# Memory attention with tokens on partitions for query products and value sums, and two DMA transposes a unit

## The chip, the cores and the metric

The kernel runs on the 8 cores of one Trainium2 chip. Each core computes 2 of the 16 sequences with the same program and no exchange. The time is the device time of the slowest core in microseconds. A profiled execution also gives the span of each core and the clock granted to its TensorE.

## The reference, cut to what matters

One layer: RMSNorm, one wide input projection, three gated branches (short convolution, forgetting attention, attention into 256 memory tokens), merge, output projection, residual, then a SwiGLU feed-forward. SEQ is 2048, D_MODEL 1024. The branch that the change touches has 4 heads of width 256:

```python
def memory_cross_attention(q, mem_n, w_mem_kv, q_g, k_g):
    b, s = q.shape[0], q.shape[1]
    kv = mem_n @ w_mem_kv
    k = kv[..., :XA_WIDTH].reshape(b, -1, XA_HEADS, XA_HEAD_DIM)
    v = kv[..., XA_WIDTH:].reshape(b, -1, XA_HEADS, XA_HEAD_DIM)
    q = rms_norm(q, q_g)
    k = rms_norm(k, k_g)
    logits = jnp.einsum('bshd,bmhd->bhsm', q, k,
                        preferred_element_type=jnp.float32) / math.sqrt(XA_HEAD_DIM)
    p = jax.nn.softmax(logits, axis=-1).astype(v.dtype)
    return jnp.einsum('bhsm,bmhd->bshd', p, v).reshape(b, s, XA_WIDTH)
```

Its result goes through `w_br_xa`, is multiplied by a sigmoid gate and added to the other branches.

## The kernel before

The whole order of work is one list of steps, written out by hand (`order_all`), which each engine's program walks, taking the steps that are its own. A step waits by semaphores for what it reads and for the buffer it writes. `take` gives buffers (PSUM banks, `tmp`, `pb` and so on) in the order of the list, and notes in `before` which step frees each. The matrices are bf16, PSUM is f32. Weights come in chunks of 512 KB in bf16 on chip (POOL's DMA, L893), each loaded when its place is free. SP's queue carries the loads and stores of x, and the DMA transposes, in the order of the list.

A batch runs through: norm, value products, forgetting attention (`order_fox`) with convolution work between, then three merges of 32 chunks. A merge chunk (`order_merge`) is 8 matmuls of 512 columns for a gate (`gate`), a sigmoid on ScalarE (`gsig`, L1216), 8 for a projection (`proj`), and a product and a sum on VectorE (`gmul`, L1390; `madd`, L1397). The memory's keys and values (`order_mem`: `mk`, `mv`) are woven into the merge of the convolution branch, and so are the first query products.

The memory attention (`order_xa`) goes through 16 units a batch, a unit being one head `hx` and one tile `T` of 512 tokens. For a unit:

- `mm` of kind `xq` (L1004): 2 x 8 matmuls with a weight block of 128x128 stationary and 512 tokens moving. The result has features on partitions. `sq` (L1176) squares it.
- `ss` (L915): two matmuls with ones sum the squares over partitions, `rln` (L1190) and `rs` (L1200) make the reciprocal root as a full 128x512 tile, `kqn` (L1360) multiplies the products by it and by the gain into `xq_tile`.
- `xqk` (L915): scores with memory tokens on partitions, two banks of two matmuls of 512; `xexp` (L1235) takes exponentials into `pb`.
- `xl` (L915): two matmuls with ones sum the exponentials; `xlln` (L1241) and `xlrec` (L1245) give the reciprocal as a full tile.
- `xpv` (L915): four matmuls of 512, value columns stationary, features on partitions; `yxa` (L1447) multiplies by the reciprocal into `yc_v`, from which `proj` reads.

In chunk n the list has the products of unit n, the scores of unit n-1, the sums and outputs of unit n-2, and then the norm of unit n. The last chunks of the attention alternate with the first ones of the `xa` merge. A trace row named `L915` is the helper `group`, L1004 the loop of `mm`, L1369 and L1375 the same pair of steps (reciprocal, product) of the forgetting attention as the change adds here, L1135 and L1197 norms of other stages, L824 and L832 the existing DMA transposes (128x1024 for norms, 128x512 for the forgetting attention's outputs).

Of the kernel before, what the change touches and what calls it, by code (L numbers as in the profile page):

```python
# [8 lines left out]
F32 = mybir.dt.float32  # L9
# [199 lines left out]
def order_mem(b):  # L209
# [92 lines left out]
def order_all():  # L302
    chunks = []
    for b in range(NB):
# [27 lines left out]
def build_program():  # L332
# [175 lines left out]
    XA_RING = ("X", (4, 5, 6, 7))  # L508

    def first_slot(k):  # L510
        return k[2] == 0 and k[-1] == 0

    begun = set()
    for step in steps:
        kind, k = step
        if kind in ("part", "mm"):
            if k not in begun:

                ring = mm_ring["mk"] if k[0] == "xq" and first_slot(k) else mm_ring.get(k[0], ("P", (0, 1, 2, 3)))
# [3 lines left out]
        elif kind == "ss":  # L523
            ring = {"kq": ("S", (0, 1, 2)), "mk": ("mss", (6,)), "xq": ("mss", (6,)) if first_slot(k) else XA_RING}[k[0]]
# [11 lines left out]
        elif kind == "xqk":  # L536
            take(step, "bank", next_of(*XA_RING), ("xexp", k))
        elif kind == "xpv":
            take(step, "bank", next_of(*XA_RING), ("yxa", k))
        elif kind == "xl":  # L540
            take(step, "bank", next_of(*XA_RING), ("xlln", k))
# [13 lines left out]
        elif kind == "xn":  # L555
            take(step, "xnb", next_of("xnb", (0, 1)), ("dtr" if turned_by_dma(k) else "tr", k))
        elif kind == "sq":
            end = ("ss", k[:-1]) if k[0] == "mk" else ("ss", (k[0], k[1], k[2], k[4])) if k[0] == "xq" else ("ss", k)
            take(step, "sq", next_of("sq", (0, 1)), end)
        elif kind == "rln":  # L560
            end = k if k[0] == "kq" else k[:3] + (1,) + k[3:]
            if k[0] != "kq" or k[3] == 1:
                take(step, "tmp", next_of("tmp01", (0, 1)), ("kqn", end))
        elif kind == "xlln":
            take(step, "tmp", next_of("tmp23", (2, 3)), ("yxa", k + (1,)))
# [14 lines left out]
        elif kind == "xexp":  # L580
            take(step, "pb", next_of("pb", range(4)), ("xpv", k[:3] + (1,)))
# [6 lines left out]
    for kind, k in steps:  # L588
        if kind == "dtr":
            s = place[("xn", k)]  # L590
            dtr_count[s] += 16
            dtr_value[k] = (s, dtr_count[s])

# [27 lines left out]
    with ExitStack() as es:  # L621
# [9 lines left out]
        sem = {kind: semaphore("s_" + kind) for kind in per_kind if kind not in ("part", "xload", "yload", "x1st", "ost", "dtr", "ytr")}  # L631
        s_dtr = [semaphore(f"dtr{i}") for i in range(2)]
        s_ytr = [semaphore(f"dyt{i}") for i in range(2)]
        s_w = {p: semaphore(f"dw{p[0]}{p[1]}") for ps_ in W_PLACES for p in ps_}
# [15 lines left out]

        def transposed(i):
# [13 lines left out]
        aT_v = VYC[:, 0:NF * 1024].rearrange("p (a b) -> p a b", a=NF)  # L665
        memT_v = VYC[:, 0:2048].rearrange("p (a b) -> p a b", a=KC)
# [17 lines left out]
        cols = sb("cols", [128, 39], F32)  # L684
# [9 lines left out]
        xa_V = Q1[:].rearrange("p (a b) -> p a b", a=2)  # L694
# [38 lines left out]

        def chunk_tile(c):
# [19 lines left out]
        def xq_tile(hx):  # L754
            c0 = 8192 + (hx % 2) * 4096
            return VYC[:, c0:c0 + 4096].rearrange("p (a b) -> p a b", a=2)
# [24 lines left out]
        def sync_program(e):  # L781
# [3 lines left out]
            for step in steps:  # L785
                kind, k = step
                if kind == "xload":
# [16 lines left out]
                    if s >= 3:  # L804

                        e.wait_ge(*at("xpv", (b, 3, 3, 1)))
# [745 lines left out]
```

## Time and profile before

| | |
|---|---|
| runs before, us | 2935.07, 3147.76, 3274.93 (median 3147.76) |
| the profiled execution's own time, us | 2941.61 |
| its span, slowest core, us | 2940.1 (cores 2927.4 to 2940.1) |
| granted TensorE clock, mean of a core | 0.998 to 0.999 |
| TensorE, ScalarE, VectorE busy | 98%, 44%, 34% |
| memory attention, first and second batch | about 764 to 868 us and 2214 to 2319 us of the span |

Busy time of an engine is the time in which an instruction of it runs. Matmuls are pipelined: each shows about 0.38 us with 512 columns while the next begins 0.216 us after it, so paces are read from starts, not from lengths. A chain of waits follows the work that ended last back to what released each step.

### The profile page before, as it was taken

How to read it: one execution, taken by the hardware profiler on the slowest of the kernel's cores; microseconds unless marked ns; L12 is line 12 of the kernel's file. 1: busy time of each engine (PE TensorE's matmuls, PEld its weight loads, DVE VectorE, ACT ScalarE, POOL GpSimd, SP SyncE). 2: the span in 40 equal slices, each digit the busy share in tenths (PEclk: the TensorE clock that was granted, in tenths of full speed). 3: DMA queues.
4: the chain of work that ended last, by engine and by line, in shares of the span. 5: the costliest groups of instructions: out<-in, count | busy, mean ns of one | idle time of the engine just before them, and what ended most of it. 6: DMA issues, size and time to landing. Idle time of an engine off the chain costs nothing.

```text
span 2940.1 us, 46040 instructions; the slowest of 8 cores (2927.4 to 2940.1 us)
## 1 busy us (share of the span) xinstructions
PE 2890.3 (98%) x15938; PEld 1407.3 (48%) x15938; DVE 1006.1 (34%) x1658; ACT 1279.3 (44%) x2194; POOL 207.0 (7%) x298
## 2 busy tenths in 40 slices
PE   6999999999999999999999999999999999999999
PEld 3555555444444444444445555554544444444444
DVE  3344444233343422122213444442334444221211
ACT  5577776233561432134116777751426514320110
POOL 1211000001000001000000000000010000000000
PEclk9999999999999999999999999999999999999999
DMA  7999502547323645685552312223552226444222
GB/s 167 95 120 125 68 14 32 74 65 83 37 32 44 200 116 144 166 196 128 139 95 31 47 25 33 34 37 47 85 65 30 51 41 222 120 132 163 98 81 100
DMA packets 272767, 262.88 MB, mean 89 GB/s; under 512 B 78330, under 2 KB 225440, under 8 KB 272544
## 3 DMA queue, kind: packets, MB, share of 16 engines
q0 software_dynamic: 169312, 153.65, 33.1%
q1 hardware_dynamic: 102304, 105.93, 14.2%
q8 instruction: 136, 2.23, 0.3%
q14 instruction: 87, 0.71, 0.1%
q10 hardware_dynamic: 928, 0.35, 0.0%
HBM read 293.99 MB, written 50.86 MB: 117 GB/s over the span
## 4 chain that ended last, share of the span: by engine, by line
PE 94%; ACT 2%; issue 2%; DMA 1%; DVE 1%; ACTq 0%; POOL 0%; DVEq 0%; POOLq 0%
PE bank L1004 76%; PE bank_tr L1004 6%; PE bank L1080 4%; PE bank L1064 4%; PE bank L915 3%; DMA W<-w_br_conv 1%; DMA W<-w_in 1%; PE bank_tr L915 1%; PE bank_tr L1031 1%; PE bank L1068 0%; ACT sq L1176 0%; ACT pb L1210 0%; PE bank L1019 0%; ACT tmp L1200 0%; DVE tmp L1432 0%
## 5 line engine op out<-in xcount | busy, mean ns | idle before, releaser
L1004 PE MATMUL bank<-R,W 128*128 128x512 bf16 x4400 | 1036.6, 380 | 3.3 <-DVE VYC L1465 3.3
L1004 PEld LDWEIGHTS bank<-R,W 128*128 128x128 bf16 x4400 | 425.1, 98 | 485.5 <-issue 6.1
L1210 ACT ACTIVATE pb<-bank,bias_all,key_scale 128x512 bf16<-128x512 f32 (+3 forms) x640 | 440.5, 712 | 170.4 <-PE bank L1064 103.7
L1004 PE MATMUL bank<-VYC,W 128*128 128x512 bf16 (+1 forms) x1600 | 363.0, 370 | 1.5 <-DMA W<-w_br_conv 1.3
L1004 PE MATMUL bank<-R,VYC 128*128 128x512 bf16 x1472 | 328.6, 379 | 0.0
L1250 ACT ACTIVATE tmp<-bank 128x512 f32<-128x512 f32 x176 | 104.9, 597 | 466.0 <-PE bank L1004 465.8
L1216 ACT ACTIVATE tmp<-bank 128x512 f32<-128x512 f32 x192 | 114.5, 597 | 439.9 <-PE bank L1004 439.7
L1465 DVE TENSOR_TENSOR VYC<-bank,tmp 128x512 bf16<-128x512 f32 x176 | 121.2, 691 | 458.1 <-PE bank L1004 389.5
L1004 PEld LDWEIGHTS bank<-VYC,W 128*128 128x128 bf16 x1600 | 156.2, 98 | 179.1 <-issue 4.2
L1080 PE MATMUL bank<-VYC,pb 128*128 128x129 bf16 x2176 | 229.2, 220 | 7.0 <-DVE tmp L1375 4.4
L1080 PEld LDWEIGHTS bank<-VYC,pb 128*128 128x128 bf16 x2176 | 171.5, 98 | 133.8 <-issue 8.8
L1004 PE MATMUL bank<-W,R 128*128 128x512 bf16 x960 | 222.6, 385 | 7.4 <-DMA W<-w_in 7.3
L1004 PEld LDWEIGHTS bank<-R,VYC 128*128 128x128 bf16 x1472 | 144.2, 98 | 174.3 <-issue 1.1
L1064 PE MATMUL bank<-R 128*128 128x512 bf16 (+3 forms) x640 | 217.1, 348 | 0.8 <-ACT tmp L1190 0.8
L1004 PE MATMUL bank<-W,VYC 128*128 128x512 bf16 x832 | 194.3, 379 | 0.0
L1004 PE MATMUL bank<-R 128*128 128x512 bf16 x696 | 173.8, 379 | 0.0
L1390 DVE TENSOR_TENSOR tmp<-bank,tmp 128x512 f32<-128x512 f32 x128 | 88.5, 691 | 248.8 <-PE bank L1004 237.6
L1004 PE MATMUL bank<-VYC 128*128 128x512 bf16 x640 | 151.2, 379 | 0.0
L1004 PEld LDWEIGHTS bank<-W,R 128*128 128x128 bf16 x960 | 92.4, 99 | 114.1 <-issue 15.0
L1004 PE MATMUL bank_tr<-R,W 128*128 128x512 bf16 x528 | 135.1, 379 | 0.0
L1176 ACT ACTIVATE sq<-bank 128x512 bf16<-128x512 f32 (+1 forms) x167 | 96.3, 577 | 81.1 <-PE bank L1004 79.1
L893 POOL DMA_DIRECT2D W<-w_in x63 | 56.6, 903 | 1024.4 <-PE bank L1004 898.2
(136 smaller groups left out, 2419.0 us busy)
## 6 DMA issues: line engine op xcount, KB each, us to landing
W<-w_in POOLq DMA_DIRECT2D x63, 512.0 KB, 9.4
xt<-x SPq DMA_DIRECT2D x52, 512.0 KB, 6.3
Q<-out SPq DMA_DIRECT2D x64, 256.0 KB, 3.5
out<-Q SPq DMA_DIRECT2D x64, 256.0 KB, 2.6
VYC<-w_fg POOLq DMA_DIRECT2D x24, 512.0 KB, 6.7
W<-w_fo POOLq DMA_DIRECT2D x24, 512.0 KB, 4.6
W<-w_fu POOLq DMA_DIRECT2D x22, 512.0 KB, 5.8
VYC<-w_fu POOLq DMA_DIRECT2D x22, 512.0 KB, 4.2
```

Source lines behind the costliest of these rows:

```text
L893: nc.gpsimd.dma_start(out=to, in_=src).then_inc(s_w[w_place[c]], 16)
L915: m = nc.tensor.matmul(out, lhsT=l, rhs=r, start=(i == 0), stop=(i == n - 1))
L1004: m = nc.tensor.matmul(out, lhsT=l, rhs=r, start=(i == 0), stop=(i == len(pairs) - 1))
L1031: m = nc.tensor.transpose(out=bank_tr[:, kc, :], in_=xn[:, kc * 128:(kc + 1) * 128], identity=ident_bf[:])
L1064: m = nc.tensor.matmul(s[:, c0:512], lhsT=kq_tile(b, 0, h)[:, j * 128:(j + 1) * 128], rhs=kq_tile(b, 1, h)[:, qb * 512 + c0:(qb + 1) * 512 ...
L1080: m = nc.tensor.matmul(o_block(q), lhsT=p[:, q * 128:(q + 1) * 128], rhs=V_tile(h, j), start=(j == 0 and q % 2 == 0), stop=(j == 4 * qb + ...
L1176: act(out=sqs[place[step]][:, 0:n], in_=bank[place[("mm", k)]][:, 0:n], func=AF.Square).then_inc(sem["sq"], 1)
L1210: act(out=pbs[place[step]][:, c0:512], in_=bank[place[("qk", k)]][:, c0:512], func=AF.Exp, scale=key_scales(h, j // 4)[:, j % 4:j % 4 + 1] ...
L1216: act(out=tmps[place[step]][:], in_=bank[place[("mm", ("gate",) + k)]], func=AF.Sigmoid).then_inc(sem["gsig"], 1)
L1250: act(out=tmps[place[step]][:], in_=bank[place[("mm", ("fg",) + k)]], func=AF.Silu).then_inc(sem["silu"], 1)
L1390: nc.vector.tensor_tensor(out=dst, in0=pr, in1=sg[:], op=ALU.mult).then_inc(sem["gmul"], 1)
L1465: nc.vector.tensor_tensor(out=aT_v[:, f, T2 * 512:(T2 + 1) * 512], in0=bank[place[("mm", ("fu",) + k)]], in1=tmp_of("silu", k)[:], op=ALU. ...
```

## The change

Two products turn round, so that tokens stand on partitions. In the query products the tokens are stationary (128 at a time) and the head's 256 weight columns move: 32 matmuls of 256 columns. The squares are summed by ScalarE's accumulator, four sums in `xss` for each token partition, and `rln` and `rs` work on these 128x4. `kqn` multiplies by them as a broadcast, into `xnb`; the gain of the queries has gone into that of the keys (`cols` 39 and 40). A DMA transpose, `qtr`, turns the unit back (128x1024 bf16) for `xqk`, which is otherwise as before.

In the value sums the exponentials are stationary and the head's 256 value columns move with a 257th of ones (`xvones`): 8 matmuls of 257 columns in four banks. `xrec` takes the reciprocal of that column, `xnorm` multiplies, and a DMA transpose, `xtr`, brings the unit to `yc_v`'s place in blocks of unit and tile. `ss` for queries, `xl`, `xlln`, `xlrec` and `yxa` are gone.

The products of a unit now stand two chunks ahead of its scores, so two units' products are woven into the convolution merge. Banks in this stage are taken from all eight by `soonest_free`. In the `xa` merge chunks 3 and 4 change places. The value matrix moves from `Q1` into `VYC`.

```diff
@@ order_mem, xq_norm, order_xa, order_all @@
+    out[-1].append(("xvones", b))
...
-    return [("ss", k), ("rln", k), ("rs", k)] + [("kqn", ("xq", b, hx, c, T)) for c in range(2)]
+    return [("rln", k), ("rs", k)] + [("kqn", ("xq", b, hx, c, T)) for c in range(2)] + [("qtr", k)]
...
-        if n < len(seq):
-            chunk += xq_products(b, *seq[n])
+        if n + 1 < len(seq):
+            chunk += xq_products(b, *seq[n + 1])
...
-            chunk += [("xl", k), ("xlln", k), ("xlrec", k)]
-            for c in range(2):
-                chunk += [("xpv", k + (c,)), ("yxa", k + (c,))]
-        if n < len(seq):
-            chunk += xq_norm(b, *seq[n])
+            for q in range(4):
+                chunk += [("xpv", k + (q,)), ("xrec", k + (q,)), ("xnorm", k + (q,))]
+            chunk.append(("xtr", k))
+        if n + 1 < len(seq):
+            chunk += xq_norm(b, *seq[n + 1])
...
-        chunks += weave(merge[:28], order_mem(b), 1) + weave(merge[28:], [xq_products(b, 0, 0), xq_norm(b, 0, 0)], 1)
+        chunks += weave(merge[:27], order_mem(b), 1) + weave(merge[27:], [xq_products(b, 0, 0), xq_norm(b, 0, 0), xq_products(b, 0, 1), xq_norm(b, 0, 1)], 1)
...
-        chunks += [[("xload", ("2", b, t)) for t in range(5)]] + merge[2:]
+        chunks += [[("xload", ("2", b, t)) for t in range(5)]] + [merge[2], merge[4], merge[3]] + merge[5:]
@@ buffers @@
-            take(step, "bank", next_of(*XA_RING), ("xexp", k))
+            take(step, "bank", soonest_free(range(8)), ("xexp", k))
...
-            take(step, "bank", next_of(*XA_RING), ("yxa", k))
+            take(step, "bank", soonest_free(range(8)), ("xnorm", k))
@@ sync_program @@
+                elif kind == "xtr":
+                    b, hx, T = k
+                    e.wait_ge(*at("xnorm", k + (3,)))
+                    e.wait_ge(*at("mm", ("proj", "conv", b, 7, 3)))
+                    s, value = xtr_value[k]
+                    c0 = V_END + (hx * 4 + T) * 1024
+                    nc.sync.dma_start_transpose(out=VYC[:, c0:c0 + 1024].rearrange("p (a b) -> p a b", a=8),
+                                                in_=yx_tile(k)[0]).then_inc(s_xtr[s], 16)
+                elif kind == "qtr":
+                    e.wait_ge(*at("kqn", k[:3] + (1,) + k[3:]))
...
+                    nc.sync.dma_start_transpose(out=xq_tile(k).rearrange("p (a b) -> p a b", a=8),
+                                                in_=xnbs[place[("xqt", k)]][:]).then_inc(s_qtr[s], 16)
@@ tensor_program @@
+                        for i in range(2):
+                            t0 = T * 512 + (2 * c + i) * 128
+                            for kc in range(KC):
+                                m = nc.tensor.matmul(out[:, i * 256:(i + 1) * 256], lhsT=H(b)[:, kc, t0:t0 + 128],
+                                                     rhs=chunk_tile(w)[:, kc, :], start=(kc == 0), stop=(kc == KC - 1))
...
-                                e.wait_ge(*at("yxa", (b, 3, T, 1)))
+                                for hx in range(4):
+                                    e.wait_ge(*turned_xa((b, hx, T)))
...
+                    e.wait_ge(*turned_xq(("xq", b, hx, T)))
+                    xq = xq_tile(("xq", b, hx, T)).rearrange("p (t c n) -> p c t n", t=4, c=2)
...
+                    group(bank[place[step]][:, 0:257],
+                          [(pbs[place[("xexp", (b, hx, T, mc))]][:, q * 128:(q + 1) * 128], xa_V[:, mc, hx, 0:257])
+                           for mc in range(2)], sem["xpv"])
@@ scalar_program @@
+                            e.wait_ge(sem["sq"], nth[step] - 1)
+                        sums = xq_sums(("xq", b, hx, T))
+                        for i in range(2):
+                            m = act(out=sqs[c][:, i * 256:(i + 1) * 256],
+                                    in_=bank[place[("mm", k)]][:, i * 256:(i + 1) * 256], func=AF.Square,
+                                    accum_out=sums[:, 2 * c + i:2 * c + i + 1])
...
+                        act(out=sums, in_=sums, func=AF.Ln, scale=1.0 / 256, bias=EPS).then_inc(sem["rln"], 1)
@@ vector_program @@
+                        nc.vector.tensor_tensor(
+                            out=xnbs[place[("xqt", u)]][:, c * 512:(c + 1) * 512].rearrange("p (a b) -> p a b", a=2),
+                            in0=bank[place[("mm", k)]].rearrange("p (a b) -> p a b", a=2),
+                            in1=sums.unsqueeze(2).to_broadcast([128, 2, 256]), op=ALU.mult).then_inc(sem["kqn"], 1)
...
+                elif kind == "xnorm":
+                    b, hx, T, q = k
+                    y, rec = yx_tile(k[:3])
+                    e.wait_ge(*at("xrec", k))
+                    nc.vector.tensor_tensor(out=y[:, q * 256:(q + 1) * 256], in0=bank[place[("xpv", k)]][:, 0:256],
+                                            in1=rec[:, q:q + 1].to_broadcast([128, 256]),
+                                            op=ALU.mult).then_inc(sem["xnorm"], 1)
```

## Rows read from the trace of the kernel before

**Rows 1.** The page's head and its busy line

```profile
span 2940.1 us, 46040 instructions; the slowest of 8 cores (2927.4 to 2940.1 us)
...
PE 2890.3 (98%) x15938; PEld 1407.3 (48%) x15938; DVE 1006.1 (34%) x1658; ACT 1279.3 (44%) x2194; POOL 207.0 (7%) x298
```

**Rows 2.** Waits of TensorE over the span: us in total, times, longest

```profile
PE bank L915 <- DVE VYC L1360: 1.1, 1, 1.1
...
PE bank L915 <- ACT pb L1235: 0.9, 1, 0.9
```

**Rows 3.** The chain that ended last, first batch's stage: start, us, what

```profile
787.54 3.45 PE bank L1004 x16
...
848.44 3.45 PE bank L1004 x16
```

**Rows 4.** Busy us by stretch: PE, PEld, DVE, ACT, POOL, clock, DMA share, GB/s

```profile
764.00:868.00 104.00, 101.96 (x469) 44.19 (x468) 42.72 (x65) 75.07 (x129) 4.12 (x5) 1.00 0.30 32
```

**Rows 5.** Timeline of PE in the memory keys: start, us, line

```profile
648.60 3.64 PE L1004 MATMUL bank<-VYC,W 128*128 128x512 bf16 x24
652.08 1.89 PE L1004 MATMUL bank<-R,W 128*128 128x512 bf16 x8
...
655.53 0.38 PE L915 MATMUL bank<-sq,ones_bf 128*128 128x256 bf16 x2
```

**Rows 6.** ScalarE groups by form: busy us, mean ns, idle before

```profile
L1176 ACT ACTIVATE sq<-bank 128x512 bf16<-128x512 f32 x151 | 90.2, 597 | 72.1 <-PE bank L1004 70.1
...
L1197 ACT ACTIVATE key_scale<-key_scale 128x4 f32<-128x4 f32 x64 | 13.1, 205 | 5.9
...
L1135 ACT ACTIVATION_READ_ACCUMULATOR u<-xt 128x1 f32 x56 | 10.7, 190 | 0.0
...
L1176 ACT ACTIVATE sq<-bank 128x256 bf16<-128x256 f32 x16 | 6.1, 384 | 9.0 <-PE bank L1004 9.0
```

**Rows 7.** VectorE groups by form: busy us, mean ns

```profile
L1390 DVE TENSOR_TENSOR tmp<-bank,tmp 128x512 f32<-128x512 f32 x128 | 88.5, 691 | 248.8 <-PE bank L1004 237.6 <-ACT tmp L1216 11.2
...
L1375 DVE TENSOR_TENSOR tmp<-bank,tmp 128x256 bf16<-128x256 f32 x128 | 54.4, 425 | 14.0 <-DVE tmp L1369 0.9
...
L1369 DVE RECIPROCAL tmp<-bank 128x2 f32<-128x2 f32 x128 | 21.0, 164 | 108.6 <-PE bank L1080 106.6 <-DMA VYC<-tmp 1.9
```

**Rows 8.** DMA issues: count, KB each, median us to landing

```profile
out<-Q SPq DMA_DIRECT2D x64, 256.0 KB, 2.6
...
VYC<-tmp SPq DMA_TRANSPOSE x56, 2.4
R<-xnb SPq DMA_TRANSPOSE x32, 5.9
```

**Rows 9.** One line's transposes of 128x1024, a pair in a row

```profile
L824 SPq DMA_TRANSPOSE R<-xnb x2: 1392/1436/1481, 1135.0 to 1136.5; - x2
...
DMA to landing us min/median/max: 3.5/3.7/3.9
```

**Rows 10.** Timeline of ScalarE in the stage

```profile
805.71 3.62 PE L1004 MATMUL bank<-R,W 128*128 128x512 bf16 x16
...
809.42 0.60 ACT L1176 ACTIVATE sq<-bank 128x512 bf16<-128x512 f32 x1 [1.13 <-PE bank L1004]
```

**Rows 11.** DMA of two stretches: queues, and shares in 40 slices

```profile
q1 hardware_dynamic: 4352, 1.05, 5.8%
...
DMA  0000195000000000980000000009800000000079
```

**Rows 12.** One line's transposes of 128x512, beside weight loads

```profile
L832 SPq DMA_TRANSPOSE VYC<-tmp x1: 1422/1422/1422, 1676.2 to 1676.2; - x1
...
DMA to landing us min/median/max: 6.8/6.8/6.8
```

**Rows 13.** The weight load ahead of that transpose: start, us, line

```profile
1674.83 0.87 POOL L893 DMA_DIRECT2D W<-w_in  x1 [1.67 <-PE bank_tr L1004]
```

**Rows 14.** Busy us of a feed-forward stretch, columns as in rows 4

```profile
1283.00:1290.00 7.00, 6.05 (x21) 2.43 (x22) 4.43 (x7) 1.88 (x2) 0.74 (x2) 0.76 0.96 161
```

More of the change, by code:

```diff
@@ L517, in build_program @@
             if k not in begun:
-                ring = mm_ring["mk"] if k[0] == "xq" and first_slot(k) else mm_ring.get(k[0], ("P", (0, 1, 2, 3)))
+                if k[0] == "xq":
+                    ring = mm_ring["mk"] if first_slot(k) else ("all", range(8))
+                else:
+                    ring = ("any", range(7)) if k[1] == "xa" else mm_ring.get(k[0], ("P", (0, 1, 2, 3)))
                 at_ = next_of(*ring) if ring[0] in IN_TURN else soonest_free(ring[1])
@@ L556, in build_program @@
             take(step, "xnb", next_of("xnb", (0, 1)), ("dtr" if turned_by_dma(k) else "tr", k))
+        elif kind == "sq" and k[0] == "xq":
+            if k[3] == 0:
+                take(step, "xs", next_of("xs", range(3)), ("kqn", k[:3] + (1,) + k[4:]))
         elif kind == "sq":
-            end = ("ss", k[:-1]) if k[0] == "mk" else ("ss", (k[0], k[1], k[2], k[4])) if k[0] == "xq" else ("ss", k)
+            end = ("ss", k[:-1]) if k[0] == "mk" else ("ss", k)
             take(step, "sq", next_of("sq", (0, 1)), end)
@@ L561, in build_program @@
             end = k if k[0] == "kq" else k[:3] + (1,) + k[3:]
-            if k[0] != "kq" or k[3] == 1:
+            if k[0] == "mk" or k[0] == "kq" and k[3] == 1:
                 take(step, "tmp", next_of("tmp01", (0, 1)), ("kqn", end))
-        elif kind == "xlln":
-            take(step, "tmp", next_of("tmp23", (2, 3)), ("yxa", k + (1,)))
+        elif kind == "xrec" and k[3] == 0:
+            take(step, "yq", next_of("yq", range(3)), ("xtr", k[:3]))
+        elif kind == "kqn" and k[0] == "xq" and k[3] == 0:
+            k = (k[0], k[1], k[2], k[4])
+            take(("xqt", k), "xqt", next_of("xqt", (0, 1)), ("qtr", k))
+            take(("xqd", k), "xqd", next_of("xqd", range(4)), ("xqk", k[1:] + (1,)))
         elif kind == "lfadd":
@@ L580, in build_program @@
         elif kind == "xexp":
-            take(step, "pb", next_of("pb", range(4)), ("xpv", k[:3] + (1,)))
+            take(step, "pb", next_of("pb", range(4)), ("xpv", k[:3] + (3,)))
         elif kind == "uhead":
@@ L592, in build_program @@
             dtr_value[k] = (s, dtr_count[s])
+    xtr_value = {}
+    xtr_count = [0] * 3
+    for kind, k in steps:
+        if kind == "xtr":
+            s = place[("xrec", k + (0,))]
+            xtr_count[s] += 16
+            xtr_value[k] = (s, xtr_count[s])
+    qtr_value = {}
+    qtr_count = [0] * 2
+    for kind, k in steps:
+        if kind == "qtr":
+            s = place[("xqt", k)]
+            qtr_count[s] += 16
+            qtr_value[k] = (s, qtr_count[s])
     ytr_value = {}
@@ L629, in semaphore @@
             return es.enter_context(nc.semaphore(name))
-        sem = {kind: semaphore("s_" + kind) for kind in per_kind if kind not in ("part", "xload", "yload", "x1st", "ost", "dtr", "ytr")}
+        sem = {kind: semaphore("s_" + kind) for kind in per_kind if kind not in ("part", "xload", "yload", "x1st", "ost", "dtr", "ytr", "xtr", "qtr")}
         s_dtr = [semaphore(f"dtr{i}") for i in range(2)]
         s_ytr = [semaphore(f"dyt{i}") for i in range(2)]
+        s_xtr = [semaphore(f"dxt{i}") for i in range(3)]
+        s_qtr = [semaphore(f"dqt{i}") for i in range(2)]
         s_w = {p: semaphore(f"dw{p[0]}{p[1]}") for ps_ in W_PLACES for p in ps_}
@@ L863, in sync_program @@
                 e.wait_ge(s_ytr[s], ytr_count[s])
+                e.wait_ge(s_qtr[s], qtr_count[s])
+            for s in range(3):
+                e.wait_ge(s_xtr[s], xtr_count[s])
         def pool_program(e):
@@ L957, in operands @@
                     src = [yfox_tile(kc)[:, tcols(T)] for kc in range(KC)]
+                elif name == "xa":
+                    src = [yx_v[:, kc // 2, T, kc % 2] for kc in range(KC)]
                 else:
@@ L965, in tensor_program @@
                 free = before.get(step)
-                if kind in ("ss", "tr", "wf", "dz", "dc", "de", "cols", "qk", "xqk", "xpv", "xl", "pv") and free:
+                if kind in ("ss", "tr", "wf", "dz", "dc", "de", "cols", "qk", "xqk", "xpv", "pv") and free:
                     e.wait_ge(*at(*free))
@@ L973, in tensor_program @@
                         out = out[:, 0:NMEM]
-                    pairs = operands(k)
+                    pairs = operands(k) if what != "xq" else []
                     first = done_of.get(k, 0)
```

131 lines of the change are left out of this document (77 added, 54 removed).

## The prediction

> **What bounds the kernel now.** First the page's head and busy line [rows 1]: TensorE (PE) is busy for 98% of the span, VectorE (DVE) for 34%, ScalarE (ACT) for 44%. So work counts if TensorE issues it, or if TensorE waits for it. Next I looked at where it waits in the memory attention: once at the head (for the normalized queries, 1.1 us) and once at the tail (for the exponentials, 0.9 us) of each batch's stage [rows 2]; the rows stand twice, once for each batch, 4.0 us in all. Third, the chain inside that stage [rows 3] is nothing but matmuls: the products of a unit start at 787.54 and ten units later at 848.44, so a unit (one head, 512 tokens) takes 6.09 us. Last, over the first batch's 104 us ScalarE is busy for 75 and VectorE for 43, so there is room beside TensorE [rows 4].
>
> **Price of a matmul.** The timeline of the memory keys mixes both widths [rows 5]. From 652.08 to 655.53 run 16 matmuls of 512 columns: 0.2156 us each. From 648.60 to 652.08 run 24, which the view merges under the shape of the first: 8 of a projection with 512 columns and 16 of the memory keys (`mk`) with the 256 memory tokens. So the sixteen take 3.48 - 1.725 = 1.755 us, 0.110 each, a new weight load with every one.
>
> **Products.** Before: 16 matmuls of 512 with the weights stationary. After: 32 of 256 with the tokens stationary. 16 x 0.2156 = 3.45 becomes 32 x 0.110 = 3.51. Same columns, nothing won.
>
> **Sums by ones.** The `ss` step (2 matmuls of 512, squares against ones) and `xl` (2 more, exponentials against ones) go: 4 x 0.2156 = 0.86 us a unit off TensorE.
>
> **Scores and value sums.** `xqk` keeps 4 of 512: 0.86. `xpv` had 4 of 512, 0.86, and has 8 of 257, 0.88. The extra column carries the sum of the exponentials.
>
> **Unit on TensorE.** Before 28 x 0.2156 = 6.04, measured 6.09, so 0.05 of small gaps. After 3.51 + 0.86 + 0.88 = 5.25, with the same gaps 5.30. There are 32 units: 32 x 0.79 = 25.3 us off the path, if nothing else sets the unit. That is the whole direct gain, 0.9% of the span.
>
> **ScalarE.** Before, eight full-width steps a unit (two squares, logarithm and exponential of the norm, two score exponentials, logarithm and exponential of the division), all close to the square's 0.597 [rows 6], 4.8 us. After: four squares of 256 columns at 0.384, each with an accumulator read at 0.190 (both rows stand there, the read behind the square of another norm), 2.30; the norm as two steps on four columns, 0.205 each; two score exponentials, 1.19. Sum 3.90 of 5.30. Hidden under TensorE.
>
> **VectorE.** Before, four full-width products of 0.69 us or a little more, 2.8. After: two full-width products at 0.691, four reciprocals at 0.164, four 256-wide products at 0.425, all by rows of the same operations [rows 7]: 3.74 of 5.30. Hidden too, but in its order the value sums of an older unit stand ahead of the norm of the new one, which matters next.
>
> **The two transposes.** New on SP's queue, in this order in a chunk: `xtr` (outputs of the unit two back), then `qtr` (the normalized queries). 64 transposes of 128x1024. The trace has 32 of that size for the norms and 64 of half of it for the forgetting attention [rows 8]: the median landing is 5.9 us, that of half-size ones 2.4. A pair issued back to back held SP for 1.4 and 1.5 us and landed in 3.5 and 3.9 [rows 9]; this is the pattern of the change, so I take 3.7, with 3.5 and 5.9 as ends.
>
> The chain from a unit's first product, t = 0: the second square starts 3.71 us after the products as in [rows 10] (805.71 to 809.42), and takes 1.15, 4.9; two score exponentials, 6.1; the two small steps with their hand-overs, 6.6. VectorE meanwhile works from 4.9 on the four value sums, each 0.164 + 0.10 + 0.425 (the 0.10 for the hand-over is an estimate): until 7.7. Then both norm products, 9.2. SP issues `xtr` at 7.8 and is free at 9.3; `qtr` goes at 9.3 and lands at 13.0. TensorE wants it two units later, behind that chunk's products: 2 x 5.30 + 3.5 = 14.1. Slack 1.1 us, so the landing may be 4.8. Beyond it, each unit stretches by half the excess, because a lag is spread over two units while the value sums move along with it. I price landing L at (L - 4.8)/2 a unit over some 28 units: 0 at 3.5 or 3.7, 15 us at 5.9.
>
> Of DMA rates the Trainium skill (Advanced Engine Details and Errata, X-Bar Transpose) says that transposes are as fast as ordinary DMAs. By the profile a plain store of the same 256 KB lands in 2.6 us [rows 8]; by that rule L would be near 2.6, the sum has no term for L, and the median of 5.9 would be due to neighbours.
>
> **Weight loads.** Four in each batch's stage, one for each head's quarter (three and the start of a fourth in [rows 11]), each filling the DMA engines for about two slices of 2.2 us, some 4.5. A half-size transpose issued 1.4 us after a load landed in 6.8 instead of 2.4 [rows 8, 12, 13]. A load is issued as a head's last products end, t = 4.2, so `qtr` at 9.3 comes 5.1 later, when the load's 4.5 are over but for what `xtr` has taken from it. Ends: nothing, or (6.8 - 2.4) - 1.1 = 3.3 us each. I take 0.5, near the lower end for that reason: 8 loads, 4 us; the upper end is 26.
>
> **Head and tail.** The head's waits vanish, since two units' products are now woven ahead, and the tail's wait for the exponentials changes its place: -4.0. At the tail no more products stand between the scores. `xqk` of unit 14 would come at 5.3 us after the start of the chunk before, and its queries land at 13.0 - 5.3 = 7.7: 2.4 us of wait. Then one projection waits for `xtr` of unit 12 (about 0.3) and one for unit 14 (about 0.2). I take 3.0 a batch, +6. With L at 5.9 it is 5 a batch. Elsewhere a stretch of 7 us that begins with such a wait shows a granted clock of 0.76 [rows 14]; in the stage it stands at 1.00 with waits of about 1 us [rows 4]. So no term; at most it is 0.24 of 7 us, 1.7 a batch.
>
> **What is free.** The `xload` steps for the next stage stand behind the last `xtr` on SP, but what they bring is first used behind 30 projection chunks of 3.45 us each. The banks: eight are taken in a unit and eight freed a unit earlier, so no new wait. The swapped places of merge chunks 3 and 4 keep the count of matmuls and give unit 15's transpose 3.45 us more.
>
> **Sum.** Against the profiled execution's own 2941.6: - 25.3 - 4.0 + 6 + 4 = 2922.3. The three runs shown have their lowest at 2935.1 and median at 3147.8; the profiled one is within 0.3% of the lowest, and my number is for such an undisturbed execution, all cores at a granted clock of 1.0.
>
> **Rivals.** (a) Landings like the median row, 5.9: + 15 in the units, + 4 at the tails, minus 1 of load waits already in it, 2940. For it: half of all 1024-wide transposes land no sooner [rows 8]. Against it: they run in stages with stores and loads of 512 KB beside them; this stage has a DMA share of 0.30 and 32 GB/s without the transposes [rows 4]. (b) The queue of transposes becomes the bound, and the kernel is slower than before: two transposes of this size cost about 2 x 1.45 us of all sixteen engines in a unit (eight half-size ones took 5.8% of 100 us, 0.73 each [rows 11]), with the loads' share this is 0.8 of the DMA time. It decides from (L - 4.8)/2 x 28 = 19.3, L = 6.2; with L = 7.3 the time is 2922 + 35 = 2957. Of such sharing the skill (DMA: Bandwidth & Descriptors, Queues, rings and completion order) says that an engine takes turns between queues packet by packet; that is this rival's mechanism, and the 6.8 above agrees with it. (c) The shorter matmuls don't keep 0.110 in a run of 40, because a weight load stands with each: at 0.13 a piece, + 0.8 a unit, 2948. Against it: sixteen in a row hold 0.110. (d) Nothing is late at all: 2941.6 - 25.3 - 4.0 = 2912.
>
> **Chances.** Forecast with (d) 0.59; (a) 0.19; (b) 0.18, of which 0.04 is above 3000; (c) 0.04. The range runs from 2904 (d, less the 0.3% between undisturbed runs) to 2958, which takes in (a), (c) and half of (b). 2% is 59 us and more than the whole direct gain, so faster by over 2% has 0.02; slower 0.05; within 2%, about what a measurement of this kernel tells from no change, 0.93.
>
> **What would show it.** Starts of products 5.3 us apart in the stage; 256-column matmuls at 0.110; transposes landing under 4.8 us; a wait of `xqk` for a DMA of 2 to 3 us at each tail, none at the head. PE busy falls by 27 us. The prediction is wrong if the stage's units stay at 6 us or more with `xqk` waiting for the transpose of the queries, and the first thing to read is then the landing time.

## The result and the profile after

| | before | after |
|---|---|---|
| median of comparable runs, us | 2938.0 | 2930.2 |
| the profiled execution's own time, us | 2941.6 | 2929.1 |
| ratio after / before, 95% interval | | 0.998 [0.9971, 0.9988] |

The time lies in the predicted range, and within 2%, but the gain is about 8 us between the medians, where the prediction's sum has 19.3. The medians are taken over the executions whose eight cores ran at about one clock (11 before, 9 after).

The head and the busy line of the page after; they answer to [rows 1]:

```profile
span 2927.5 us, 47712 instructions; the slowest of 8 cores (2918.9 to 2927.5 us)
PE 2868.1 (98%) x16450; PEld 1460.3 (50%) x16450; DVE 1028.2 (35%) x1853; ACT 1235.6 (42%) x2322; POOL 207.0 (7%) x298
```

TensorE's busy time fell by 22.2 us, where 27 were forecast. So most of the matmul saving is real, and something else took part of it back. Next, TensorE's waits over the span (us in total, times, longest); they answer to [rows 2], whose two rows are gone:

```profile
PE bank L981 <- DMA VYC<-xnb: 14.2, 5, 5.0
...
PE bank L1082 <- DMA VYC<-VYC: 2.8, 1, 2.8
...
PE bank_tr L981 <- DMA VYC<-xnb: 1.8, 2, 0.9
```

`VYC<-xnb` is `qtr`, the transpose of the queries, and `VYC<-VYC` is `xtr`, that of the outputs. Together they cost 18.8 us in eight waits; the sum had 10 for tails and loads. Where these waits are shows the timeline of TensorE in the first batch's stage (start, us, what; in brackets the wait ahead of it):

```profile
776.24 1.36 PE L981 MATMUL bank<-VYC,Q 128*128 128x512 bf16 x4 [2.91 <-DMA VYC<-xnb]
...
779.11 4.19 PE L1075 MATMUL bank<-W,R 128*128 128x256 bf16 x32
784.04 1.02 PE L981 MATMUL bank<-VYC,Q 128*128 128x512 bf16 x4 [0.73 <-DMA VYC<-xnb]
...
785.78 3.66 PE L1075 MATMUL bank<-W,R 128*128 128x256 bf16 x32
...
791.06 1.91 PE L1075 MATMUL bank_tr<-W,R 128*128 128x256 bf16 x16
...
850.13 1.86 PE L981 MATMUL bank<-VYC,Q 128*128 128x512 bf16 x4 [4.98 <-DMA VYC<-xnb]
```

Between the waits the products of a unit start 5.28 us apart (785.78 to 791.06). Behind the first wait the same 32 products take 4.19 instead of 3.66, and behind the last one four score matmuls take 1.86 instead of 1.02: the clock has fallen. The stretches show it (columns as in [rows 4]): the head, a middle without waits, the tail.

```profile
772.00:784.00 12.00, 8.39 (x57) 5.91 (x54) 4.58 (x12) 5.14 (x22) 0.89 (x1) 0.86 1.39 145
803.00:830.00 27.00, 27.00 (x227) 21.61 (x226) 16.74 (x53) 14.74 (x60) 0.87 (x1) 1.00 0.89 133
840.00:862.00 22.00, 17.02 (x96) 9.85 (x94) 11.46 (x36) 9.17 (x23) 0.88 (x1) 0.84 0.56 90
```

Why the queries are late is read from two other views. First POOL's timeline, each row a load of 512 KB of weights:

```profile
764.29 0.87 POOL L959 DMA_DIRECT2D W<-w_in  x1 [32.01 <-PE bank L1082]
766.02 0.87 POOL L959 DMA_DIRECT2D W<-w_br_xa  x1 [0.85 <-PE bank L1082]
773.87 0.89 POOL L959 DMA_DIRECT2D W<-w_in  x1 [6.98 <-PE bank L1075]
...
821.74 0.87 POOL L959 DMA_DIRECT2D W<-w_in  x1 [20.33 <-PE bank L1075]
843.95 0.88 POOL L959 DMA_DIRECT2D W<-w_br_xa  x1 [21.34 <-PE bank L1075]
```

A sixth, left out here, starts at 800.53. Then the query transposes, L895: one issued at 764.9, one at 826.4, one at 843.7, and all sixteen of the stage (how long SP was held, first and last start; landing):

```profile
L895 SPq DMA_TRANSPOSE VYC<-xnb x1: 1232/1232/1232, 764.9 to 764.9; - x1
DMA to landing us min/median/max: 11.2/11.2/11.2
...
L895 SPq DMA_TRANSPOSE VYC<-xnb x1: 2587/2587/2587, 826.4 to 826.4; - x1
DMA to landing us min/median/max: 6.2/6.2/6.2
...
L895 SPq DMA_TRANSPOSE VYC<-xnb x1: 1249/1249/1249, 843.7 to 843.7; - x1
DMA to landing us min/median/max: 6.3/6.3/6.3
...
L895 SPq DMA_TRANSPOSE VYC<-xnb x16: 1231/1252/2694, 754.6 to 848.6; - x16
DMA to landing us min/median/max: 3.1/3.4/11.2
```

The median landing, 3.4 us, is better than the 3.7 of the sum. The late ones stand beside weight loads: 11.2 between the two at 764.29 and 766.02, 9.6 (issued at 774.3) 0.4 us behind the one at 773.87, 6.3 ahead of the one at 843.95 by 0.2 us, 6.2 as late as 4.7 us behind the one at 821.74. Being within a microsecond of a load is not enough by itself: the transposes issued at 799.9 and 821.1, 0.6 us ahead of one, still land in 3.2 and 3.3. The wait of 0.89 us that ends at 832.74 is for the one of 826.4, so the landing that TensorE does not notice is 6.2 - 0.9 = 5.3 us, where the prediction had 4.8.

**The measure for the experiments.** A whole run differs from the next by some us, so besides its ratio each kernel is told by the length of its stage in the profiled execution: from the 65th matmul after the start of the convolution merge (those of a transpose by TensorE counted) to the end of the first 64 products with `w_o`, first and second batch, the median of the six cores whose matmul records are complete. This holds the merges and the memory attention, and at its end about 14 us of `w_o` that are the same in every kernel; what lies outside is within 2 us of 644, 1106 and 501 us in every kernel, by the same median. "Half" is the time in such a stage at the lower of the two clock levels, 1.2 GHz, the median again. Each length is from one execution, and its cores differ: stage 1 goes from 332.8 to 337.7 us over the six cores of after, and from 330.5 to 337.2 in e_busy. A difference of 1 or 2 us in one stage between two of these kernels proves little by itself.

| kernel | stage 1 | stage 2 | half 1, 2 | ratio to before, 95% |
|---|---|---|---|---|
| before | 338.2 | 338.4 | 0, 0 | 1 |
| after | 335.0 | 332.9 | 10.2, 5.1 | 0.998 [0.9971, 0.9988] |
| e_loads | 330.2 | 330.5 | 1.7, 1.7 | 0.9964 [0.9937, 0.999] |
| e_busy | 333.2 | 331.4 | 0, 0 | 0.9966 [0.9946, 0.9986] |
| e_fill | 331.2 | 331.1 | 3.4, 3.4 | 0.9954 [0.9934, 0.9975] |
| e_both | 331.8 | 337.1 | 5.1, 6.8 | 0.9992 [0.9962, 1.0022] |
| e_sums | 329.8 | 329.8 | 0, 0 | 0.9937 [0.9919, 0.9955] |
| e_queries | 340.3 | 340.1 | 3.4, 5.1 | 1.0023 [1.0013, 1.0033] |
| e_collide | 335.5 | 338.5 | 8.5, 8.5 | one run, 2937.7 us |
| e_lead | 329.8 | 326.9 | 3.4, 0 | 0.994 [0.9928, 0.9953] |
| e_lead_fill | 324.5 | 324.8 | 0, 0 | 0.9913 [0.9899, 0.9927] |
| e_best | 324.5 | 324.9 | 0, 0 | 0.9909 [0.989, 0.9928] |

By the prediction's terms the two stages should be 676.6 - 19.3 = 657.3 long. They are 667.9: 10.6 us too long, 8.7 us shorter than before.

### The profile page after: what moved, and what is told of

It is laid out like the page before. It is cut to its first block, busy times and chain, and to the rows that moved or that the text cites. A ratio compares the mean times of both kernels' runs of the same rounds, so it can differ in the third digit from the quotient of the medians.

```text
span 2927.5 us, 47712 instructions; the slowest of 8 cores (2918.9 to 2927.5 us)
## 1 busy us (share of the span) xinstructions
PE 2868.1 (98%) x16450; PEld 1460.3 (50%) x16450; DVE 1028.2 (35%) x1853; ACT 1235.6 (42%) x2322; POOL 207.0 (7%) x298
## 4 chain that ended last, share of the span: by engine, by line
PE 94%; DMA 2%; issue 2%; ACT 1%; DVE 1%; ACTq 0%; SPq 0%; DVEq 0%; POOL 0%; POOLq 0%
PE bank L1082 74%; PE bank_tr L1082 6%; PE bank L1156 4%; PE bank L1140 4%; PE bank L1075 3%; PE bank L981 2%; DMA VYC<-xnb 1%; DMA W<-w_in 1%; PE bank_tr L1107 1%; PE bank L1144 0%; PE bank_tr L1075 0%; ACT sq L1263 0%; ACT pb L1306 0%; PE bank L1095 0%; PE bank_tr L981 0%
## 5 line engine op out<-in xcount | busy, mean ns | idle before, releaser
L1082 PE MATMUL bank<-R,W 128*128 128x512 bf16 x3888 | 921.0, 380 | 0.0
L1082 PEld LDWEIGHTS bank<-R,W 128*128 128x128 bf16 x3888 | 375.3, 98 | 419.5 <-issue 2.1
L1577 DVE TENSOR_TENSOR Q<-bank,Q 128x512 f32<-128x512 f32 x64 | 44.1, 692 | 246.6 <-PE bank L1082 202.7
L1082 PEld LDWEIGHTS bank<-W,VYC 128*128 128x128 bf16 x832 | 81.4, 98 | 98.1 <-issue 0.4
```

Source lines behind the costliest of these rows:

```text
L1082: m = nc.tensor.matmul(out, lhsT=l, rhs=r, start=(i == 0), stop=(i == len(pairs) - 1))
L1577: nc.vector.tensor_tensor(out=x, in0=bank[place[("mm", ("fo",) + k)]], in1=x, op=ALU.add).then_inc(sem["foadd"], 1)
```

## The experiments

Theory: the unit pays as forecast, and it is lost at head and tail to query transposes that land late beside weight loads, and to the lower clock that follows the longer waits. Rivals: the tail lacks matmuls whatever the loads do; the lower clock is no cost of its own; one of the two parts alone is what costs.

**e_loads: other times for the loads.** The loads of the first three gates and projections of the `xa` merge are each held until the products of a later unit end (the last one until the last query transpose has landed), and don't go as soon as their place is free.

```diff
+                        held_to = {("gate", "xa", 0): (1, 1), ("proj", "xa", 0): (1, 3), ("gate", "xa", 1): (2, 1),
+                                   ("proj", "xa", 1): (2, 3), ("gate", "xa", 2): (3, 0),
+                                   ("proj", "xa", 2): (3, 3)}.get((c[0],) + c[2:])
+                        if held_to: e.wait_ge(*at("mm", ("xq", c[1], held_to[0], 1, held_to[1])))
+                        if (c[0],) + c[2:] == ("proj", "xa", 2): e.wait_ge(*turned_xq(("xq", c[1], 3, 3)))
```

> Edit: on the changed kernel, the weight loads of the xa merge that fall at the head of the attention stage (three between 764 and 774 us in the first batch) and in it are held back and spread, each issued at the end of the products of a later unit, the last one after the last query transpose has landed. Nothing else moves. Theory A (the head's and the tail's waits come from query transposes that land late because they share the DMA engines with these loads): the three query transposes at the head land in 3 to 4 us instead of 8 to 11, the head's waits (about 3.6 us in the first batch, 4.8 in the second) vanish, the tail's wait for the queries of unit 14 falls from 5.0 to about 2.4 us, the second batch's wait of 2.8 us for an output transpose shrinks, half-rate clock in the stages falls from 10.2 and 6.8 us to below 4. Time about 15 us under the changed kernel, near 2916 us. Theory B (the transposes are late by themselves, as two share one queue): landings and waits stay, time within 3 us of the changed kernel, near 2930.

Measured: the stages are 7.2 us shorter in sum than after's. The transpose of 764.9 has become one at 768.2 and lands in 4.4 instead of 11.2; the waits of the first batch are down to 5.5 us:

```profile
L895 SPq DMA_TRANSPOSE VYC<-xnb x1: 1239/1239/1239, 768.2 to 768.2; - x1
DMA to landing us min/median/max: 4.4/4.4/4.4
...
PE bank_tr L986 <- DMA VYC<-xnb: 2.9, 1, 2.9
PE bank L986 <- DMA VYC<-xnb: 1.9, 1, 1.9
PE bank L1087 <- DMA VYC<-VYC: 0.7, 1, 0.7
```

No wait is left at the head in either batch, so the loads do cause the head's waits. At the tail the wait for the scores falls from 5.0 to 1.9 us, behind a transpose that lands in 3.2: that is the 2.4 of the prediction's sum, a little smaller, and it does not come from the loads. The second batch keeps 11.9 us of waits, the longest 3.8: a load that is moved meets another transpose. So the gain is half of the 15 us that theory A expected.

**e_busy: the waits filled with matmuls.** Ahead of three scores of each batch some matmuls are added whose result nobody reads.

```diff
+                    extra = {(0, 1): 10, (0, 2): 3, (3, 2): 12}.get((hx, T), 0) if mc == 0 else 0
+                    for i in range(extra):
+                        nc.tensor.matmul(bank[place[step]], lhsT=H(b)[:, 0, 0:128], rhs=H(b)[:, 0, 0:512], ...)
                     e.wait_ge(*turned_xq(("xq", b, hx, T)))
```

> Edit: on the changed kernel, ahead of the wait for the query transpose, TensorE runs extra matmuls of 512 columns into the bank that the scores are about to take: 10 for unit 1, 3 for unit 2, 12 for unit 14 of each batch (2.2, 0.6 and 2.6 us), which is at most the idle time there. The waits end at the same moment, but TensorE is busy for most of them. Theory A2 (after the long waits the granted clock is halved for 3.4 or 6.8 us, and that costs as much as the waits): half-rate time in both stages falls from 17 us to 3.4 or none, and the time is 5 to 8 us under the changed kernel, near 2924. Theory B2 (the half rate falls together with idle time and costs nothing more): the time is the same within 1.5 us, or longer by the matmuls that do not fit, up to 3 us.

Measured, stretch and timeline of TensorE:

```profile
772.00:784.00 12.00, 12.00 (x94) 8.99 (x92) 4.57 (x12) 7.35 (x25) 0.89 (x1) 1.00 1.31 150
...
776.44 2.32 PE L1165 MATMUL bank<-R 128*128 128x512 bf16 x10
...
845.92 2.75 PE L1165 MATMUL bank<-R 128*128 128x512 bf16 x12
...
853.60 1.87 PE L981 MATMUL bank<-VYC,Q 128*128 128x512 bf16 x4 [4.93 <-DMA VYC<-xnb]
```

In the same 12 us of the head the clock is 1.00 instead of 0.86, so the matmuls do keep it up. By the stages the lower clock costs 1.8 and 1.5 us, 3.3 in sum, with all the late landings still there; the expectation was 5 to 8. At the tail of this core the fill of 2.75 us is too short: 4.93 us of wait are left, and the scores behind it take 1.87 again. So the clock may have taken somewhat more than 3.3. But the 3.3 is an estimate: it is within the spread of the cores given above, and the intervals of the whole runs overlap.

**e_fill: other matmuls at the tail.** Three gates of the `xa` merge and a projection change places, so that more matmuls stand ahead of the last scores.

```diff
-        chunks += xa[:-2] + merge[:1] + xa[-2:-1] + merge[1:2] + xa[-1:]
+        chunks += xa[:-3] + [merge[0][:2], merge[1][:2]] + xa[-3:-2] + [merge[0][2:]] + xa[-2:-1]
+        chunks += [merge[2][:2], merge[1][2:]] + xa[-1:]
```

> Edit: on the changed kernel, the gate products of the first three chunks of the xa merge (8 matmuls each, which need nothing of the attention) are placed ahead of the scores of unit 14 (two of them) and ahead of the first projection that waits (one). The loads stay. If the tail's waits (5.0 us in the first batch, about 4 in the second with the output transpose's 2.8) can be filled by work at hand: they fall to 1 to 2 us in all, the half-rate stretch of 6.8 us behind them goes, time 8 to 12 us under the changed kernel, near 2920. If the late landing only moves to the next step that needs one (units 12 to 15 follow one another through the same queue), the wait turns up at the projections and the time is within 3 us of the changed kernel.

**e_both: the two together.**

> Edit: the spread loads and the gate products placed ahead, together. If theory A and the filling both hold, the stage costs what its matmuls cost: waits under 2 us a batch, no half rate, each stage 12 to 13 us shorter than in the kernel before, time near 2910 us, ratio to the kernel before about 0.991. If either fails, it stands with the better one of the two alone.

Measured: e_fill gains 5.6 us over after in the stages (8 to 12 were expected), the first batch's tail wait shrinking from 5.0 to 2.1 us by its timeline:

```profile
855.31 1.69 PE L982 MATMUL bank<-VYC,Q 128*128 128x512 bf16 x4 [2.06 <-DMA VYC<-xnb]
```

But e_both, which should add the gains, is 1 us longer than after. One reason is in its second batch, the waits, then a transpose of outputs and POOL's load:

```profile
PE bank L1088 <- DMA VYC<-VYC: 4.9, 2, 4.6
...
L887 SPq DMA_TRANSPOSE VYC<-VYC x1: 1243/1243/1243, 2298.5 to 2298.5; - x1
DMA to landing us min/median/max: 8.0/8.0/8.0
...
2298.24 0.87 POOL L965 DMA_DIRECT2D W<-w_br_xa  x1 [25.47 <-DMA VYC<-xnb]
```

The load is issued 0.3 us ahead of the transpose, which lands in 8.0 us, and a projection waits 4.6 us for it. So the gain of a moved load depends on what it meets in its new place.

**e_sums and e_queries: one part alone.** The first turns the value sums and keeps the query products with features on partitions; the second does the reverse. Each has one kind of transpose.

```diff
 e_sums, order_xa:    ("ss", k), ("rln", k), ("rs", k), ("kqn", ...)           as before, one chunk of lead
                      ("xpv", k + (q,)), ("xrec", k + (q,)), ("xnorm", k + (q,)), ("xtr", k)
 e_queries, order_xa: ("rln", k), ("rs", k), ("kqn", ...), ("qtr", k)          two chunks of lead
                      ("xl", k), ("xlln", k), ("xlrec", k), ("xpv", k + (c,)), ("yxa", k + (c,))
```

> Edit: the value sums alone are turned (8 matmuls of 257, reciprocal and product per partition, one DMA transpose a unit for the outputs); the queries keep weights stationary, the norm by ones and no transpose, one chunk ahead of the scores. Banks by the change's rule. By the price of the matmuls a unit is 0.86 + 0.43 - 0.88 = 0.41 us shorter on TensorE, 6.6 us a batch. Theory A (what is lost is lost at the queries' transposes): the stage from the convolution merge to the end of the xa merge, 338.3 us in the kernel before, falls to 331 to 333 us in both batches, which is as good as the whole change (335.0 and 332.9), with no half-rate clock. Rival (the outputs' transpose costs as much, since both merges wait for it): the stage stays at 336 or more.

> Edit: the queries alone are turned (tokens stationary, norm as four columns, one DMA transpose a unit, two chunks ahead); the value sums keep values stationary, their sums by ones, logarithm and exponential on full tiles. A unit is 0.43 - 0.06 = 0.37 us shorter on TensorE, 5.9 us a batch. Theory A: the head's waits (3 to 5 us) and the tail's (3 to 5 us) are all here, with the half-rate clock behind them, so the stage is 338 to 341 us, not under that of the kernel before. Rival (each part holds half of the waits): 334 to 336 us.

Measured: the value sums alone gain 17.0 us in the stages, twice what the whole change does, and end at 329.8 where 331 to 333 were expected; the query products alone lose 3.8, and the interval of their ratio, 1.0013 to 1.0033, lies above 1: this part by itself makes the kernel slightly slower. Either part drops two of the four matmuls by ones, 0.43 us a unit or 13.8 us. So the query part gives 17.6 us back, and the other gains 3.2 on top; before had 4.0 us of waits at head and tail, and most of the 3.2 stands against those. The waits of e_queries, first batch:

```profile
777.75 1.02 PE L982 MATMUL bank<-VYC,Q 128*128 128x512 bf16 x4 [2.39 <-DMA VYC<-xnb]
785.47 1.02 PE L982 MATMUL bank<-VYC,Q 128*128 128x512 bf16 x4 [1.90 <-DMA VYC<-xnb]
...
856.21 1.01 PE L982 MATMUL bank<-VYC,Q 128*128 128x512 bf16 x2 [3.70 <-DMA VYC<-xnb]
```

Two shorter ones, left out here, end at 809.15 and 833.24. Its loads in that time start at 766.32, 768.05, 775.90, 803.12, 826.81 and 850.90, and each wait ends 5 to 10 us after the start of one of them. There is no `xtr` in this kernel, so the second transpose of a unit isn't what makes `qtr` late. e_sums waits 1.1 us for VectorE at the head of each batch, as before does, and on this core once, in the second batch, 1.6 us for a transpose of outputs:

```profile
PE bank L974 <- DVE VYC L1410: 1.1, 1, 1.1
...
PE bank L1066 <- DMA VYC<-VYC: 1.6, 1, 1.6
```

An output has many chunks of time before its projection; a query has two.

**e_collide: loads put beside the transposes.** Two loads are held until the norm of a unit, which is when its `qtr` is issued.

```diff
+                        held_to = {("proj", "xa", 1): (2, 1), ("gate", "xa", 2): (3, 1)}.get(...)
+                        if held_to: e.wait_ge(*at("kqn", ("xq", c[1], held_to[0], 1, held_to[1])))
```

> Edit: on the changed kernel two weight loads of each batch's stage are moved from the end of the products to the moment at which the transpose of the queries of unit 9 and of unit 13 is issued. The work is the same. Theory A: these two transposes of queries land in 7 to 9 us instead of 3.2 to 4.7 (0.9 to 2.9 us of load at half share after the two are issued together), with a wait of 2 to 4 us each, so the stage is 4 to 8 us longer than in the changed kernel. Theory B: their landing does not depend on the load, and the stage is as before, 333 to 335 us.

Measured in the first batch:

```profile
817.99 0.88 POOL L962 DMA_DIRECT2D W<-w_br_xa  x1 [42.62 <-PE bank L1078]
...
L895 SPq DMA_TRANSPOSE VYC<-xnb x1: 1217/1217/1217, 818.6 to 818.6; - x1
DMA to landing us min/median/max: 7.6/7.6/7.6
...
PE bank L984 <- DMA VYC<-xnb: 14.6, 5, 6.0
```

The transpose issued 0.6 us behind a load lands in 7.6 us, where the quiet ones take 3.1 to 3.4. That is the cause made on purpose, though the kernel as a whole moved by little: the stages are 0.5 and 5.6 us longer where 4 to 8 each were expected, and it is one run.

**e_lead: one more chunk of lead.** Products and norm of a unit come three chunks ahead of its scores, with eight places for the turned queries.

```diff
-        if n + 1 < len(seq): chunk += xq_products(b, *seq[n + 1])
+        if n + 2 < len(seq): chunk += xq_products(b, *seq[n + 2])
...
+        weave(merge[:25], order_mem(b), 1) + weave(merge[25:], [f(b, 0, T) for T in range(3) for f in (xq_products, xq_norm)], 1)
```

> Edit: on the changed kernel, the products of a unit stand three chunks ahead of its scores instead of two, with three units' products woven into the convolution merge; the weight loads stay where they are. A landing may then be some 5.3 us longer before TensorE waits. Theory A (too little slack for landings of 6 to 11 us beside weight loads): the waits at the head go (a landing of 9.6 fits in 3.7 + 1.1 + 5.3 = 10.1), the one of 0.9 us inside goes, the tail's wait for unit 14 falls from 5 to about 1 us because its products come one chunk earlier. Stage 328 to 330 us in both batches, no or 3.4 us of half rate, time 8 to 12 us under the changed kernel. Theory C (the engine order: value sums and norms on VectorE set the rhythm, lead does not help): stage as in the changed kernel, 333 to 335.

Measured, one landing and the waits of the first batch:

```profile
L895 SPq DMA_TRANSPOSE VYC<-xnb x1: 1232/1232/1232, 768.6 to 768.6; - x1
DMA to landing us min/median/max: 10.4/10.4/10.4
...
PE bank L1082 <- DMA VYC<-VYC: 4.0, 1, 4.0
```

A landing as late as in after, 10.4 us, and nobody waits for it. What is left of DMA waits on this core in this batch is the one for the outputs at the tail; presumably because one more chunk of products has gone from there, which no run separates. Stages 11.2 us shorter than after's.

**e_lead_fill and e_best: lead, and gates at the tail.** e_lead_fill adds to e_lead three gates of the `xa` merge ahead of the first projection that waits for outputs; e_best also spreads the loads.

```diff
-        chunks += xa[:-2] + merge[:1] + xa[-2:-1] + merge[1:2] + xa[-1:]
+        chunks += xa[:-2] + [merge[0][:2], merge[1][:2], merge[2][:2], merge[0][2:]] + xa[-2:-1] + [merge[1][2:]] + xa[-1:]
```

> Edit: products three chunks ahead, and at the tail the gate products of the first three chunks of the xa merge placed ahead of the first projection, the one that waited 2 to 4 us for an output transpose. The weight loads stay. With both leads the stage should cost its matmuls and gaps: 338.3 - 2.0 of old waits - 12.6 = 323.7 us is the floor; with the 1.0 to 1.5 us of waits that I leave it, 325 to 326 us in both batches against 329.8 and 326.9 with the lead alone. No half rate in the stages. Time near 2916, ratio to the kernel before 0.992 to 0.993. If the filling only hands the wait on, as it did with the spread loads, the stage stays at 327 to 330.

> Edit: as the one before, and the five loads for the xa merge in the stage issued one for each second unit from unit 3 on, each at the end of that unit's products, the sixth when the last output transpose has landed. With three chunks of lead no landing beside a load is late any more, so spreading them can only help at the tail, where an output transpose beside a load landed in 5 to 6 us: 324 to 326 us a stage, at most 1 us under the one before in the first batch, the same in the second. If holding loads back makes the merge wait for its weights, the stage is longer than with the loads left alone, and a wait for a W load shows.

Measured: both end at 324.5 in the first stage, and the medians of their comparable runs are 2912 and 2909 us. A wait of e_lead_fill, on its slowest core, and all waits of TensorE in the first batch of e_best:

```profile
845.55 1.01 PE L981 MATMUL bank_tr<-VYC,Q 128*128 128x512 bf16 x2 [4.60 <-DMA VYC<-xnb]
...
PE bank L1087 <- DVE VYC L1555: 0.3, 1, 0.3
PE bank_tr L986 <- DVE xnb L1447: 0.3, 1, 0.3
```

In e_best no core waits for a DMA by more than 0.3 us in the memory attention of either batch. In e_lead_fill five of the eight still wait for a transpose of queries in the first batch, 0.8 to 4.6 us; the 4.6 is for one issued 0.1 us ahead of a load, which lands in 8.3. So three chunks of lead do not cover every landing, and the medians over cores hide it. The prediction's case (d) in the same measure is 676.6 - 25.3 - 4.0 = 647.3; e_lead_fill has 649.3. So nearly the whole direct gain is there once hardly anything is late. Spreading the loads on top takes away the last waits, but gives no time that these runs can tell (0.9909 against 0.9913).

## Why the prediction was right or wrong

**Matmuls.** Right. The unit is 5.28 us between waits against 5.30 by the sum, and 32 products of 256 columns run in 3.49 us, 0.109 each. e_lead_fill confirms the 25.3 within some 2 us. Rival (c), 0.13 each, doesn't hold.

**ScalarE and VectorE.** Right, they stay hidden. The rows after, by form, answer to [rows 6, 7]:

```profile
L1256 ACT ACTIVATE sq<-bank 128x256 bf16<-128x256 f32 x112 | 41.9, 379 | 65.1 <-PE bank L1075 61.6 <-DVE xnb L1442 3.3
L1256 ACT ACTIVATION_READ_ACCUMULATOR sq<-bank 128x1 f32 x112 | 22.2, 198 | 0.0
L1550 DVE TENSOR_TENSOR VYC<-bank,VYC 128x256 bf16<-128x256 f32 x110 | 46.8, 425 | 12.2 <-DVE VYC L1544 0.9
```

Borrowed prices of 384, 190 and 425 ns came out at 379, 198 and 425.

**Landing of an undisturbed transpose.** The end taken, 3.7 us, was right (median 3.4), and the median row of 5.9 was rightly left to other stages, so rival (a) doesn't hold. The Trainium skill (Advanced Engine Details and Errata, X-Bar Transpose) has transposes as fast as ordinary DMAs: the quiet ones of 256 KB land in 3.1 us here, the plain stores of that size before in 2.6 [rows 8], so the trace agrees within half a microsecond.

**Weight loads: the step that failed.** The prediction took four loads a stage, each meeting `qtr` 5 us later, at + 0.5 us each. There are six, and before has six too; the DMA row from which it took four [rows 11] begins behind the pair at the head. The pair (764.29, 766.02) and the third at 773.87 come while the first units' queries are turned, which the sum placed nowhere, and the one at 843.95 starts within a microsecond of a transpose rather than 5 us from it. Then the landing is 6.3 to 11.2 us instead of 3.7, against a slack to 4.8. The two loads in between do meet `qtr` 4.7 us later, as the prediction had it, and there the landings are 4.7 and 6.2 us: the premise that a load is over by then failed too, at the price of one wait of 0.9 us a batch on this core. The upper end, + 3.3 a load, was the better figure for those that meet a transpose. The Trainium skill (DMA: Bandwidth & Descriptors, Queues, rings and completion order) has an engine take turns between queues packet by packet: 6.3 us beside one load and 11.2 between two, against 3.1, are about two and three and a half times the quiet landing, which agrees with sharing of that kind. Why a transpose 0.6 us ahead of a load is spared is not shown.

**Head and tail: the other half of it.** "The head's waits vanish" failed: the wait for VectorE went, and waits of 2.9 and 0.7 us (first batch) and 4.0 us (second) for the transpose took its place. At the tail the sum had 2.4 for the scores and some 0.5 for projections; the first batch waits 5.0, the second 1.6 and 2.8. The 2.4 was worked out for a landing of 3.7; with 6.3 it is 5.0, and with the quiet landings of the second batch and of e_loads 1.5 to 1.9 are measured. So the mechanism was there, and the landing put into it was the wrong one.

**The clock.** Taken as no term, at most 1.7 a batch, from the row of a feed-forward stretch [rows 14]. Estimated in the way of e_busy: 1.8 and 1.5. The upper end was nearer, and its choice was tied to waits of about 1 us; once the waits were 3 to 5 us long, it was due.

**The account.** Of the 10.6 us by which the stages are longer than forecast, 3.3 are the clock (estimated by e_busy), and the other 7.3 stand against waits of 18.8 us on the slowest core where the sum had 10. The forecast also started from 2941.6, and the median of before is 2938.0: 3.6 us of the 12.5 between the two profiled executions are no gain of the change.

**Rival (b), the transposes as the bound.** Doesn't hold for the kernel: in the middle of the stage the clock is 1.00, TensorE is busy for 27.00 of 27.00 us, and the DMA share is 0.89. But sharing of the DMA engines, which this rival names, fits the single late landings.

**Still open.** Why the second batch of e_both is so much longer is told for one wait of 4.6 us, not for all of it. And the 2.0 us that e_lead_fill lacks to case (d) are not followed further.

## What to carry to other kernels

A transfer put between two steps of the busiest engine needs slack for the landing beside the largest neighbour on its queues, not for the quiet one; before pricing it, list every large transfer of the stage with its start and lay the new ones beside them, head and tail above all. Where they met here, one more step of lead took more of the loss (11.2 us) than moving the neighbours (7.2, and nothing in another arrangement). When a change has two parts that go separately, price each with its own waits: here one of them gave more than the whole.

## What the runs showed of the hardware

- A transpose of queries, 128x1024 bf16, lands in 3.1 to 3.4 us when quiet. With a load of 512 KB beside it, on the slowest cores of these runs: 6.3 to 10.1 when issued less than 0.8 us behind the load, 7.8 to 11.2 between two loads, 4.8 to 8.3 ahead of one by less than 0.5 us. But in after it is 3.2 and 3.3 ahead of a load by 0.6, and 4.7 and 6.2 behind one by 4.7. SP is held for the same 1.2 us in the quiet case and in those of 6.3, 9.6 and 11.2, so the issue's length doesn't tell it.
- Not each wait of TensorE lowers its clock. In after the waits of 2.9 and 5.0 us did, those of 0.7 and 0.9 didn't; in e_fill the 2.06 us above did (four scores in 1.69 instead of 1.02 us); in e_queries 2.39 and 1.90 didn't (granted clock 1.00 over 774 to 781) and 3.70 did, as the stretch around it shows:

```profile
855.00:862.00 7.00, 5.79 (x15) 2.10 (x16) 2.47 (x4) 2.42 (x4) 0.00 (x0) 0.53 0.94 156
```

- Where the wait was filled with matmuls of no use, the clock stayed at 1.00 (e_busy, the head).
